# Turning the rows of a mixture of experts on VectorE, in 32x32 blocks, and no longer on TensorE

**Profiler page.** How to read it: one execution, slowest core, us unless ns; L and a number is a source line. 1 busy time by engine, 2 the same in 40 slices (tenths; PEclk the granted TensorE clock), 3 DMA queues, 4 the chain that set the end, 5 groups by cost and what they waited for, 6 DMA issues and landing times. The chain is left out here.

```text
span 1307.5 us, 34089 instructions
## 1 busy us (share of the span) xinstructions
PE 1254.8 (96%) x15190; PEld 987.8 (76%) x15190; DVE 643.3 (49%) x1211; ACT 364.1 (28%) x789; POOL 117.2 (9%) x111
## 2 busy tenths in 40 slices
PE   7999999999999989999999899999999999999994
PEld 6999999999999777888876566666666666666651
DVE  6456566589898347777766122222222222222236
ACT  6435325212343153333331011111111111111114
POOL 2011011000000013111112100000000000000022
PEclk9999999999999999999998999999999999999997
DMA  6136666774544496776527999999999999999997
GB/s 245 49 123 160 171 198 154 219 199 137 157 134 133 125 335 208 227 213 208 179 92 248 347 405 415 416 411 419 420 417 419 417 418 415 408 403 427 430 416 295
DMA packets 153835, 366.42 MB, mean 280 GB/s; under 512 B 53472, under 2 KB 109024, under 8 KB 141552
## 3 DMA queue, kind: packets, MB, share of 16 engines
q1 hardware_dynamic: 143808, 329.75, 69.5%
q0 software_dynamic: 5888, 20.97, 4.3%
q10 hardware_dynamic: 4032, 14.16, 2.9%
HBM read 295.48 MB, written 69.37 MB: 279 GB/s over the span
## 5 line engine op out<-in xcount | busy, mean ns | idle before, releaser
L1249 PE MATMUL ps<-u_hi,w_hi 128*128 128x344 f32 (+1 forms) x712 | 234.1, 329 | 0.1
L1249 PE MATMUL ps<-u_lo,w_hi 128*128 128x344 f32 (+1 forms) x712 | 230.0, 323 | 0.0
L1249 PE MATMUL ps<-u_hi,w_lo 128*128 128x344 f32 (+1 forms) x712 | 229.1, 322 | 0.0
L1249 PEld LDWEIGHTS ps<-u_hi,w_hi 128*128 128x128 f32 x712 | 135.1, 190 | 5.2 <-issue 3.3
L1249 PEld LDWEIGHTS ps<-u_lo,w_hi 128*128 128x128 f32 x712 | 135.0, 190 | 0.0
L1249 PEld LDWEIGHTS ps<-u_hi,w_lo 128*128 128x128 f32 x712 | 134.9, 189 | 0.0
L2980 ACT ACTIVATE y_out<-ps 64x512 f32<-64x512 f32 x64 | 38.0, 593 | 208.2 <-PE ps L3324 207.8
L3068 DVE SCALAR_TENSOR_TENSOR hid<-act,ps 128x128 f32<-128x128 f32 x32 | 9.2, 288 | 164.3 <-ACT act L2971 164.3
L3077 DVE COPY y_out<-ps 32x256 f32<-32x256 f32 x126 | 53.1, 421 | 49.0 <-PE ps L3334 47.7
L2917 POOL DMA_INDIRECT x_rows<-u_rows,slot_row x29 | 26.5, 913 | 426.6 <-PE ps L3277 426.0
L3063 DVE SCALAR_TENSOR_TENSOR hid<-hid,ps 128x256 f32<-128x256 f32 x32 | 13.5, 421 | 83.4 <-PE ps L3284 83.4
(11 more groups left out here) (455 smaller groups left out, 2420.1 us busy)
## 6 DMA issues: line engine op xcount, KB each, us to landing
first_down_raw<-in_moe_w_down SPq DMA_DIRECT2D x11, 2048.0 KB, 40.1
second_up_raw<-in_moe_w_up SPq DMA_DIRECT2D x11, 2048.0 KB, 36.7
second_down_raw<-in_moe_w_down SPq DMA_DIRECT2D x11, 2048.0 KB, 39.7
third_gate_raw<-in_moe_w_gate SPq DMA_DIRECT2D x10, 2048.0 KB, 33.4
third_up_raw<-in_moe_w_up SPq DMA_DIRECT2D x10, 2048.0 KB, 36.5
third_down_raw<-in_moe_w_down SPq DMA_DIRECT2D x10, 2048.0 KB, 40.3
gate_raw<-in_moe_w_gate SPq DMA_DIRECT2D x10, 2048.0 KB, 33.8
up_raw<-in_moe_w_up SPq DMA_DIRECT2D x10, 2048.0 KB, 36.9
```

What stands on the lines that cost most here:

```text
L1249: mm = pe.matmul(z_of(n, r_), w[n % 3][:, k_, :], a[:, k_, c0:c1], start=(k_ == 0 and i == 0), stop=(k_ == KD - 1 and i == 2))
```

**Timings so far.**

- median of 3 runs: 1319.65 us (1312.92 to 1321.99)
- profiled execution: 1309.36 us, span 1307.5 us
- PE busy: 1254.8 us, 96%
- DVE busy: 643.3 us, 49%
- ACT busy: 364.1 us, 28%
- DMA, mean over the span: 280 GB/s
- DMA in the slices from about 785 to 1275 us: 403 to 430 GB/s, 9 tenths busy
- queue of the weight loads (q1): 329.75 MB, 69.5% of 16 engines' span

**Reference program.**

```python
def hier_moe(u, w_rg, b_rg, w_re, b_re, w_gate, w_up, w_down):
    ...
    group_prob = jax.nn.softmax(uf @ w_rg + b_rg, axis=-1)
    g_p, g_idx = lax.top_k(group_prob, 1)
    ...
    e_p, e_idx = lax.top_k(jax.nn.softmax(exp_logits, axis=-1), TOP_K)      # 2 of 32 experts per token
    weight = g_p * e_p / jnp.sum(e_p, axis=-1, keepdims=True)
    ...
    def run_block(args):
        xb, e = args
        hid = jax.nn.silu(xb @ w_gate[e]) * (xb @ w_up[e])                  # D = 1024 to 512
        return hid @ w_down[e]                                              # 512 to 1024
    y_rows = lax.map(run_block, (x_rows, block_expert)).reshape(n_rows, D_)
    out = out.at[row_tok].add(y_rows * row_w[:, None])

def reference(x, ...):
    h = concat(meta_tokens, x)                     # 16 + 1024 rows of 1024, float32
    u = rmsnorm(h, norm_mix)
    z = u @ w_in
    h = h + concat(rwkv7_mix(z), retention_mix(z)) @ w_out
    u = rmsnorm(h, norm_ffn)
    h = h + hier_moe(u, ...)
    return rmsnorm(h, norm_final)[:, N_META:]
```

**Patch.** VectorE turns the gathered rows straight from x_rows into x_t in SBUF. One slab is 32 slots: four transposes of 32 partitions, each of which takes the 32-wide blocks of 8 groups of features from 32 partitions to another group of 32 partitions. There are 12 of them per expert. The gated rows are turned in the same way, hid1 in eight transposes and hid2 in one, into h_t, which now has three buffers. TensorE's transposes and the copies from PSUM by ScalarE and VectorE are gone. In VectorE's order, the turns of hid1 and of x two experts ahead come between hid1 and hid2. The rows of the down matrix are put in another order on the host, to match h_t; each partition still reads 16 KB in one piece. For the first expert, whose gate product stands at the end of the part before, TensorE waits for two of the three slabs.

```diff
@@ -1880,10 +1880,6 @@
                 act.wait_ge(sem("logits_ready"), NTX)
                 act.wait_ge(sem("h2_stored"), 16 * NTX)
                 act.wait_ge(sem("u2_stored"), 16 * NTX)
-                act.wait_ge(sem("x_turned"), 1)
-                act.activation(x_t[0][:, 0:KD // 2, :], ps[:, 4, 0:KD // 2 * CAP].rearrange("p (k t) -> p k t", t=CAP), ACT.Copy
-                               ).then_inc(sem("x_first_ready"), 1)
-                act.wait_ge(sem("x_first_ready"), 1)
 
@@ -2244,9 +2240,10 @@
                 dve.tensor_tensor(slot_row[:, 0:NE], slot_sum[:], ps[:, ROWS_BANK, 128:128 + NE], ALU.add).then_inc(sem("slot_row_ready"), 1)
                 dve.tensor_copy(count[:], ps[:, COUNT_BANK, 192:192 + NE]).then_inc(sem("slot_row_ready"), 1)
                 dve.wait_ge(sem("slot_row_ready"), 2)
-                dve.wait_ge(sem("x_turned"), 1)
-                dve.tensor_copy(x_t[0][:, KD // 2:, :], ps[:, 5, 0:KD // 2 * CAP].rearrange("p (k t) -> p k t", t=CAP)).then_inc(sem("x_last_ready"), 1)
-                dve.wait_ge(sem("x_last_ready"), 1)
+                dve.wait_ge(sem("x_rows_loaded0"), 16)
+                for j in range(3):
+                    turn_slab(dve, x_rows[0], x_t[0], j).then_inc(sem("x_turned"), 1)
+                dve.wait_ge(sem("x_turned"), 3)
 
             @block.tensor
             def _(pe):
@@ -2726,15 +2723,9 @@
                 keep_busy(pe, ps, cst, 4, 1)
                 rows_of(NTX, ROWS_BANK, False, True)
                 keep_busy(pe, ps, cst, 4, 5)
-                pe.wait_ge(sem("x_rows_loaded0"), 16)
-                for k_ in range(KD):
-                    mm = pe.transpose(ps[:, 4 + k_ // 4, (k_ % 4) * CAP:(k_ % 4 + 1) * CAP], x_rows[0][0:CAP, k_ * P:(k_ + 1) * P], ident[0:CAP, 0:CAP])
-                mm.then_inc(sem("x_turned"), 1)
-                keep_busy(pe, ps, cst, 7, 1)
                 for b in range(2):
                     pe.wait_ge(sem(f"first_weights_loaded{b}"), 16 * 2)
-                pe.wait_ge(sem("x_first_ready"), 1)
-                pe.wait_ge(sem("x_last_ready"), 1)
+                pe.wait_ge(sem("x_turned"), 2)
                 for k_ in range(KD):
                     for lane in range(2):
...
+
+
+def turn_slab(dve, rows, turned, j):
+
+    for g in range(4):
+        ins = dve.transpose(turned[g * 32:(g + 1) * 32, :, j * 32:(j + 1) * 32],
+                            rows[j * 32:(j + 1) * 32, :].rearrange("t (k q f) -> t k q f", q=4, f=32)[:, :, g, :])
+    return ins
 
...
-        h_t = sb("h_t", 3 * P)
+        h_t = [sb(f"h_t{b}", KE, CAP) for b in range(BUFS)]
...
                 def bring_x(e):
 
-                    pool.wait_ge(sem("x_turned"), e - 2)
+                    pool.wait_ge(sem("x_turned"), 3 * (e - 2))
                     pool.indirect_dma_start(x_rows[e % BUFS][0:CAP, :], None, u2_dram, bass.IndirectOffsetOnAxis(ap=slot_row[0:CAP, e:e + 1], axis=0)
...
@@ -3026,10 +3006,8 @@
 
                 def more(n):
                     e = n + (NE - 1)
-                    x_first(e, 0)
                     tanh1(e)
                     tanh2(e)
-                    hid_turned(e)
                     y_first(e, 0)
                 over_extra(act, more)
 
...
@@ -3071,6 +3048,20 @@
                     dve.scalar_tensor_tensor(hid2[:], hid2[:], 0.5, ps[:, HIDDEN, UP2_AT:UP2_AT + QUARTER], ALU.mult, ALU.mult
                                              ).then_inc(sem("hid2_ready"), 1)
 
+                def turn_hid1(e, b):
+                    dve.wait_ge(sem("hid1_ready"), e + 1)
+                    for h in range(2):
+                        for tokens in range(2):
+                            for q in range(2):
+                                at, to = (2 * h + tokens) * 32, (2 * h + q) * 32
+                                ins = dve.transpose(h_t[b][to:to + 32, :, tokens * 32:(tokens + 1) * 32],
+                                                    hid1[at:at + 32, q * P:(q + 1) * P].rearrange("p (c f) -> p c f", f=32))
+                    ins.then_inc(sem("h_t1_ready"), 1)
+
+                def turn_hid2(e, b):
+                    dve.wait_ge(sem("hid2_ready"), e + 1)
+                    dve.transpose(h_t[b][:, :, C:CAP], hid2[:].rearrange("p (c f) -> p c f", f=32)).then_inc(sem("h_t2_ready"), 1)
+
                 def y_last(e, b, lanes=4):
                     dve.wait_ge(sem("down2_done"), e + 1)
                     for lane in range(lanes):
@@ -3080,16 +3071,26 @@
                 def body(e):
                     b = e % BUFS
                     hidden1(e)
+                    if e >= BUFS:
+                        dve.wait_ge(sem("down2_done"), e - 2)
+                    turn_hid1(e, b)
+                    if e == 0:
+                        dve.wait_ge(sem("x_rows_loaded1"), 16)
+                        turn_x(1, 1)
+                    elif e + 2 < NE:
+                        dve.wait_ge(sem(f"x_rows_loaded{(e + 2) % BUFS}"), 16 * ((e + 2) // BUFS + 1))
+                        dve.wait_ge(sem("up2_done"), e)
+                        turn_x(e + 2, (e + 2) % BUFS)
                     hidden2(e)
+                    turn_hid2(e, b)
                     if e > 0:
                         pb, pn = one_before(b, e // BUFS)
                         if pn > 0:
                             dve.wait_ge(sem(f"y_stored{pb}"), 16 * pn)
                         y_last(e - 1, pb)
                     if e == 0:
-                        x_last(1, 1)
-                    if e + 2 < NE:
-                        x_last(e + 2, (b + 2) % BUFS)
+                        dve.wait_ge(sem("x_rows_loaded2"), 16)
+                        turn_x(2, 2)
 
                 left_steps = [0]
 
...
@@ -3269,14 +3275,6 @@
 
             @block.tensor
             def _(pe):
-                def turn_x(e, b, n):
-                    pe.wait_ge(sem(f"x_rows_loaded{b}" if n is not None else "more_x_loaded"), 16 * (n + 1) if n is not None else 16 * (e - (NE - 1)))
-                    pe.wait_ge(sem("x_first_ready"), e)
-                    pe.wait_ge(sem("x_last_ready"), e)
-                    for k in range(KD):
-                        mm = pe.transpose(ps[:, X_AT + k // 4, (k % 4) * CAP:(k % 4 + 1) * CAP], x_rows[b][0:CAP, k * P:(k + 1) * P], ident[0:CAP, 0:CAP])
...
@@ -3294,44 +3292,38 @@
                     return mm
 
                 def x_ready(e):
-                    pe.wait_ge(sem("x_first_ready"), e + 1)
-                    pe.wait_ge(sem("x_last_ready"), e + 1)
+                    pe.wait_ge(sem("x_turned"), 3 * e + 3)
 
                 def gate_first(e, b):
+                    pe.wait_ge(sem("hid1_ready"), e)
                     in_halves(GATE1, b, gate_w[b]).then_inc(sem("gate1_done"), 1)
 
                 def up_first(e, b):
                     in_halves(UP1, b, up_w[b]).then_inc(sem("up1_done"), 1)
 
                 def gate_up_second(e, b):
+                    if not is_at(e, 0):
+                        pe.wait_ge(sem("hid2_ready"), e)
                     in_quarters(GATE2, 0, b, gate_w[b]).then_inc(sem("gate2_done"), 1)
                     in_quarters(HIDDEN, UP2_AT, b, up_w[b]).then_inc(sem("up2_done"), 1)
 
-                def turn_hid(e):
-                    pe.wait_ge(sem("hid1_ready"), e + 1)
-                    pe.wait_ge(sem("hid2_ready"), e + 1)
-                    for i in range(2):
-                        pe.transpose(ps[:, HIDDEN, i * P:(i + 1) * P], hid1[:, i * P:(i + 1) * P], ident)
-                    pe.transpose(ps[:, HIDDEN, 2 * P:3 * P], hid2[:], ident).then_inc(sem("hid_turned"), 1)
-
                 def down_first(e, b):
-                    pe.wait_ge(sem("h_t_ready"), e + 1)
+                    pe.wait_ge(sem("h_t1_ready"), e + 1)
                     if not is_at(e, 0):
                         pe.wait_ge(sem("y1_out"), e)
                     for k in range(KE):
-                        at = k % 2 * P + k // 2 * C
                         for lane in range(2):
-                            mm = pe.matmul(ps[lane * C:(lane + 1) * C, DOWN1, :], h_t[:, at:at + C], down_w[b][:, k, lane * 512:(lane + 1) * 512],
+                            mm = pe.matmul(ps[lane * C:(lane + 1) * C, DOWN1, :], h_t[b][:, k, 0:C], down_w[b][:, k, lane * 512:(lane + 1) * 512],
                                            start=(k == 0), stop=(k == KE - 1))
                     mm.then_inc(sem("down1_done"), 1)
 
                 def down_second(e, b):
+                    pe.wait_ge(sem("h_t2_ready"), e + 1)
                     if not is_at(e, 0):
                         pe.wait_ge(sem("y2_out"), e)
                     for k in range(KE):
-                        at = 2 * P + k * 32
                         for lane in range(4):
-                            mm = pe.matmul(ps[lane * 32:(lane + 1) * 32, DOWN2, 0:256], h_t[:, at:at + 32], down_w[b][:, k, lane * 256:(lane + 1) * 256],
```

(44 more changed lines are left out.)

**Estimate beforehand.** TensorE and DMA were both taken as full: 36 us of turns saved on TensorE, but weights only 1.2 us early, leaving 4 to 5 us at the kernel's end; likeliest 1315 us, range 1302 to 1323.

**After the run.** The kernel now needs 0.73% more time.

The kernel with the change took 1326.63 us (median, 1323.7 to 1328.85), the kernel before, measured again beside it, 1316.53 us. The ratio is 1.0073, 95% interval 1.0045 to 1.0101: slower by 10 us. The profiled execution has a span of 1322.1 us, against 1307.5 before.

A forecast was written before the change was run, and what follows sets the result against it.

The forecast's parts named there:

- DMA is the limit once TensorE loses its turns: Experts: down matrices land 1.2 us early, so TensorE, 1.14 us shorter per expert, waits for weights after one or two experts.
- a DMA with headroom: Opposite miss, in the experts: TensorE keeps the whole saving of its turns, 1284 us; faster by over 1% had chance 0.16.
- whose bytes and rate the change leaves alone: Experts: TensorE waits for weights whose bytes and rate stay as before, DMA share 1.01 at 415 GB/s.
- a few microseconds of slack to be won at the end: End of the experts: 2 to 6 us earlier, last turns and copy included; 4 to 5 us at the kernel's end.
- VectorE's price: Per expert on VectorE: 12 x transposes at 421 ns, 5.1 us; nine short ones at most 3.8 us; 13 us under 17.
- The rival in which a transpose costs three copies: Experts: VectorE needs over 20 us per expert and becomes the bottleneck, 1420 us; slower by over 1% had chance 0.05.
- the start: Before the first gate product: eight transposes stand ahead, 3.4 us, while the stream of weights runs on.

**Why the prediction was wrong: the rate of the weights did not stay what it was.**

The prediction was 1315 us, 4 to 5 us faster, in a range of 1302 to 1323; measured were 1326.63 us, 10 us slower (ratio 1.0073, 1.0045 to 1.0101). The change stayed within 1%, which had been called likeliest, but on the other side.

**Main cause.** The change let the gather of x rows start earlier in each expert, 3.63 us ahead of the store of y instead of 0.86 us, so that the two overlap little. While a gather is under way the weights get about 250 GB/s and the gather about 70, with the store or without it. Beside the gather the store's rows come on top: the DMA as a whole moves 393 GB/s, against 349 with the gather alone. On its own the store takes its bytes out of the 425 to 430 GB/s that the DMA moves when no gather is under way. So a store of 0.39 MB that is torn from the gather needs time of its own, by estimate 0.9 us per expert at 425 GB/s where the two are wholly apart.

From 850 to 1150 us the DMA moved 405 GB/s instead of 416. At 416 GB/s the 16.99 us of one expert before are 7.07 MB; at 405 GB/s these take 17.45 us, 0.46 us more, and by estimate 13 us if that holds for all 29 experts with a gather. In the two profiled executions 315 MB of the weight queue were through 13.7 us later, with spans 14.6 us apart; the medians are 10.1 us apart.

Three runs show it. With the gather of the changed kernel held back until it went 1.15 us ahead of the store (from the seventh expert on), and nothing else altered, the kernel took 1316.30 us, 1.0008 of the kernel before, at 417 GB/s. With TensorE's turns left as they were and only the gather moved 7 us later, clear of the store, the kernel took 1335.87 us, 1.0157, at 396 GB/s, and one expert lasted 17.98 us on average, 0.99 more. With VectorE's transposes merely added to the old kernel, the gather left in place, it took 1317.24 us, 1.0020, at 413 GB/s. None of them moved the store.

**Right: DMA is the limit once TensorE loses its turns.** The prediction said that weights land only 1.2 us before they are needed, so that TensorE would use up its 1.14 us per expert in one or two experts and then wait. The 1.2 us were read from one of the three down buffers; the other two matrices landed after 39.4 and 40.4 us, not 41.0, so the slack was 1.2 to 2.8 us, which changes little. TensorE waited 30.5 us for down matrices in the changed kernel, and 24.0 us even with the gather aligned at 417 GB/s. Without the gathers after the third expert one expert took 15.84 us and the kernel 1281.88 us, close to the 1284 us that the prediction gave for a DMA with headroom: TensorE's saving was real.

**Wrong: "whose bytes and rate the change leaves alone".** This is the step that failed: TensorE was to wait for weights that come as fast as before. The bytes stayed, the rate did not: 405 GB/s instead of 416. The step took the DMA's rate for a property of the transfers, while it also depends on which of them run at the same time. The diff showed where to look: the gather waits for the count of turned x rows, and that count is now reached in the middle of VectorE's work on an expert, ahead of its copy of y and so of the store.

**Wrong: a few microseconds of slack to be won at the end.** The prediction let the experts end 2 to 6 us earlier. With the gather aligned the last weights arrived no earlier than before (315 MB of the weight queue were through 1.5 us later), and the last down product of the experts ended at 1274.91 us, against 1273.53 before. What slack there was did not become time.

**Right: VectorE's price.** The prediction priced a transpose like a copy of that size. The transposes of 32x256 were priced at 421 ns and took 435; the nine short ones were bounded by 3.8 us per expert and took 8 x 303 + 312 ns = 2.7 us. VectorE was busy 195.27 of 300 us and held TensorE back only at the start. The rival in which a transpose costs three copies did not come up. The Trainium skill, in "VectorE: DVE Perf Modes", section "The three transpose paths", says that VectorE turns 32x32 blocks each by itself and gives 311 ns for 128x128 in bf16; here the transpose of hid2, 128x128 in float32, took 312 ns.

**Partly wrong: the start.** The prediction let eight transposes stand ahead of the first gate product, with the weight stream running on meanwhile. TensorE stood idle for 6.0 us there, until the x rows had landed (722.53 us) and the eight transposes of them were done, and the product began 0.94 us later than before (726.27 against 725.33). The granted clock between 722 and 732 us was 0.67 on average, against 0.83 before, and the product took 6.59 us, against 4.24 before and 3.67 at the full 2.4 GHz: after those 6.0 us of idling it ran mostly at the lower level of 1.2 GHz. The turn of the second expert's x rows made TensorE wait 4.9 us more, and the first down product began 8.1 us later (756.60 against 748.54). The weight stream did not quite run on: the DMA moved 225 GB/s from 722 to 732 us, against 340, and 0.5 MB less over 30 us, by estimate about 1 us at 416 GB/s. The kernel with the gather aligned has such waits too and ended level with the kernel before (upper end of its interval 1.0029, some 4 us), so the start is not where the 10 us went.

What stays open is why the store's rows cost so little time beside the gather. The trace shows that a 16 KB packet of weights takes 757 ns beside the gather alone, 670 beside gather and store, and 611 to 616 without the gather, but not what the engines wait for. The Trainium skill, in "DMA: Bandwidth & Descriptors", section "Queues, rings and completion order", has each DMA engine take turns between its queues. The trace agrees in the shares: beside the gather alone the two queues move 73 and 276 GB/s, about one 4 KB row to one 16 KB packet. An estimate from the rates of all queues, with one packet of each queue to a turn of an engine: a turn lasts 0.61 us with weights alone (429 GB/s), 0.77 with a store row (425), 0.94 with a gather row (349) and 1.00 with both (393). A store row adds 0.16 us to a turn by itself and only 0.06 beside a gather row, as if it filled time in which the engine waits on the gather's row; no run shows that wait. Taking turns does not by itself explain the loss, since the store takes turns with the weights in the same way and the DMA still runs at 425 GB/s.

**What to carry to other kernels.**

Where the DMA engines are full, follow what each moved instruction releases: an engine that finishes earlier lets a transfer start earlier, and what that transfer then runs beside can change the rate of all of them. Before a saving on the busiest engine is counted, compare a load's time to landing with the time until it is needed: here it was 41.0 us of 42.2, so 36 us of saved turns were worth nothing. A semaphore that was only there to protect a buffer may also have kept two transfers in step; when it moves, put the step back with a wait of its own, which here gave back the 10 us.

**What the runs showed of the hardware that was not expected.**

- While a gather of 96 rows of 4 KB is under way, the weights get 244 to 257 GB/s (5 to 9 us after its issue, in the seven kernels that gather), whether or not a store of 96 such rows runs too. All queues together move 341 to 353 GB/s with the gather and no store (in the three kernels where it stood apart for 10% of the time or more) and 382 to 395 with both (six kernels). The store without the gather leaves the whole at 424 to 428 (in the four kernels where it stood apart for 8% of the time or more).
- A time shift of 3 us between two transfers of 0.39 MB changed the whole stream from 416 to 405 GB/s.
- VectorE's 32x32 transposes, also those that go to another group of partitions, hardly touched the DMA: in the kernel with the change weights by themselves ran at 430 GB/s both while they were made and in the rest of the time. With 20 of them per expert added to the kernel before, the DMA moved 416 and 413 GB/s in two kernels, against 416.
